# The order of expert dots and expert sums in a two-layer decoder step, and two stages of it taken out

## The diff under test

The two stages "early" and "lead" are taken out; their weights go to "vectors" and "last". `follow` no longer takes a stage's sums back when one of them would come ahead of its dots; instead `due` places each sum at its even time or behind the dot step that it needs, whichever is later. VectorE's sums wait for the weighted group.

```diff
@@ class Job
-        self.running, self.next = {}, {}
+        self.running, self.next, self.lead = {}, {}, None
...
-        return self.rush * max(0.0, t - self.now) / (self.goal - self.now) if self.goal > self.now else 0.0
+        when = self.rush * self.share(t)
+        if self.lead and t >= 1.0:
+            when = max(when, self.lead.rush * self.lead.share(self.arg.need(int(t))) + 1e-6)
+        return when
+
+    def share(self, t):
+        return max(0.0, t - self.now) / (self.goal - self.now) if self.goal > self.now else 0.0
@@ class Beside, follow
-        def due(lo, hi, step):
-            return (step - lo) / (hi - lo) if hi > lo else (0.0 if step <= hi else 9.0)
-
-        def ready(goal):
-            for v in range(int(job.now) + 1, int(goal) + 1):
-                if lead.arg.need(v) > lead.now and lead.rush * due(lead.now, lead.goal, lead.arg.need(v)) > due(job.now, goal, v) + 1e-9:
-                    return False
-            return True
-        while job.goal > job.now and not ready(job.goal):
+        job.lead = lead
+        while job.goal > job.now and lead.arg.need(int(job.goal)) > lead.goal:
             job.goal = max(job.now, float(int(job.goal - 1e-6)))
@@ sums_vector
+            if j % GROUP == 0 or E.on_pe[v - 1]:
+                dve.wait_ge(G.weighed, E.g0 + E.group(q, j) + 1)
@@ hybrid_step
-                order = ("lead", "last") if last else ORDER[1 - H.i]
+                order = ("last",) if last else ORDER[1 - H.i]
...
-                if H.late and not last:
-                    with stage(nc, G, "early", "early") as (block, sem):
-                        pass
-        with stage(nc, G, "lead", "lead") as (block, sem):
-            pass
@@ the plans
-ORDER = (("early", "vectors") + ORDER_FIRST, ...
+ORDER = (("vectors",) + ORDER_FIRST, ...
-PLAN_DOTS = ({"early": 14, "vectors": 8, "norm1": 5, "xbc": 30, "tokproj": 95, "ssd": 6, "ssmout": 2, "attn0": 12, "attn1": 18, "mix": 71,
-              "lead": 32, "last": 237, "last_rush": 0.85},
+PLAN_DOTS = ({"vectors": 22, "norm1": 5, "xbc": 30, "tokproj": 95, "ssd": 6, "ssmout": 2, "attn0": 12, "attn1": 18, "mix": 71,
+              "last": 1, "last_rush": 0.85},
```

More of the change, by code:

```diff
@@ L2833 @@
 ORDER_FIRST = ("norm1", "xbc", "tokproj", "ssd", "ssmout", "ssd", "ssmout", "qkv", "attn0", "qkv", "attn1", "mix", "norm2", "pscore", "route")
-ORDER = (("early", "vectors") + ORDER_FIRST, ORDER_FIRST[:3] + ("convst",) + ORDER_FIRST[3:7] + ("ssmst",) + ORDER_FIRST[7:])
+ORDER = (("vectors",) + ORDER_FIRST, ORDER_FIRST[:3] + ("convst",) + ORDER_FIRST[3:7] + ("ssmst",) + ORDER_FIRST[7:])
 ORDER_SAMPLE = ("mix", "norm2", "pscore", "route", "norm1", "xbc", "tokproj")
 PLAN_SAMPLE = {"mix": 160, "norm2": 12, "pscore": 68, "route": 82, "norm1": 3, "xbc": 50, "tokproj": 105}
-PLAN_DOTS = ({"early": 14, "vectors": 8, "norm1": 5, "xbc": 30, "tokproj": 95, "ssd": 6, "ssmout": 2, "attn0": 12, "attn1": 18, "mix": 71,
-              "lead": 32, "last": 237, "last_rush": 0.85},
+PLAN_DOTS = ({"vectors": 22, "norm1": 5, "xbc": 30, "tokproj": 95, "ssd": 6, "ssmout": 2, "attn0": 12, "attn1": 18, "mix": 71,
+              "last": 1, "last_rush": 0.85},
              {"norm1": 4, "xbc": 35, "tokproj": 60, "convst": 5, "ssd": 6, "ssmout": 2, "attn0": 15, "attn1": 15, "mix": 115})
```

## The program it belongs to

```python
def peer_ffn(xn, wq, keys, u, v):
    ...
    def one(xb):
        ...
        fv, fi = lax.top_k(cand, PEER_TOPK)
        eidx = jnp.take_along_axis(cidx, fi, axis=-1)
        g = jax.nn.softmax(fv, axis=-1)
        act = jax.nn.gelu(jnp.einsum('thkd,td->thk', u[eidx], xb).astype(jnp.float32), approximate=False)
        return jnp.einsum('thk,thkd->td', (g * act).astype(xb.dtype), v[eidx])
...
def layer_forward(x, pos, lw, conv_prefix, h0, paged):
    ...
    x = x + (mixed @ w_out).astype(x.dtype)
    x = x + peer_ffn(rms_norm(x, norm2_g), peer_wq, peer_keys, peer_u, peer_v).astype(x.dtype)
```

## The kernel as it stood

| | |
|---|---|
| time, median of 3 | 6118.93 us (6109.17 to 6125.71) |
| the profiled execution's own time | 6095.56 us |
| its span in the profile | 6093.8 us |
| busy: TensorE, VectorE, GpSimd, ScalarE | 74%, 59%, 41%, 19% of the span |
| moved | 1467.90 MB, mean 241 GB/s |
| gathers of `u` rows / `v` rows | 1024 / 1024 of prompt tiles |
| sums on TensorE / on VectorE | 3064 matmul records / 274 |

### Profiler output for the unedited kernel

How to read it: one execution, slowest core, us unless ns; L and a number is a source line. 1 busy time by engine, 2 the same in 40 slices (tenths; PEclk the granted TensorE clock), 3 DMA queues, 4 the chain that set the end, 5 groups by cost and what they waited for, 6 DMA issues and landing times. The chain is left out here.

```text
span 6093.8 us, 52161 instructions
## 1 busy us (share of the span) xinstructions
PE 4488.3 (74%) x16596; PEld 2712.1 (45%) x16596; DVE 3624.1 (59%) x8352; ACT 1143.9 (19%) x2862; POOL 2491.0 (41%) x2215
## 2 busy tenths in 40 slices
PE   6965982577878777469788777588777878547768
PEld 5344872453534555153444556273443566212223
DVE  4056437755656667676665767774566565854441
ACT  2022310111222111020222212111222201101111
POOL 0000010245433764436543444226433475377775
PEclk9965995788889988789898989799889989779999
DMA  3300740467565998679777976458666798599998
GB/s 128 112 17 19 260 146 0 158 232 258 180 213 183 381 336 302 205 269 373 264 234 247 390 271 227 130 181 306 206 205 202 266 394 315 187 351 409 395 377 306
DMA packets 574392, 1467.90 MB, mean 241 GB/s; under 512 B 59448, under 2 KB 250264, under 8 KB 567608
## 3 DMA queue, kind: packets, MB, share of 16 engines
q0 software_dynamic: 307200, 1115.82, 51.5%
q1 hardware_dynamic: 253960, 314.47, 15.3%
q10 hardware_dynamic: 12960, 34.26, 1.4%
HBM read 1418.60 MB, written 45.80 MB: 240 GB/s over the span
## 5 line engine op out<-in xcount | busy, mean ns | idle before, releaser
L2621 PE MATMUL bank<-vring,diag 128*128 128x512 f32 (+1 forms) x3064 | 1565.5, 649 | 474.7 <-ACT diag L2602 192.2
L2507 POOL DMA_INDIRECT uring<-in_peer_u,eidx x1024 | 1186.9, 1159 | 1227.3 <-DVE uring L2539 742.3
L2574 POOL DMA_INDIRECT vring<-in_peer_v,eidx x1024 | 1134.3, 1108 | 1336.7 <-PE bank L2621 935.1
L2539 DVE SCALAR_TENSOR_TENSOR uring<-uring,xr 128x1024 f32<-128x1024 f32 x1040 | 1263.9, 1222 | 585.2 <-DMA uring<-in_peer_u,eidx 540.0
L2621 PEld LDWEIGHTS bank<-vring,diag 128*128 128x128 f32 (+1 forms) x3064 | 572.8, 202 | 1279.7 <-issue 815.4
L634 PE MATMUL bank<-wt,xT 128*128 128x512 f32 (+3 forms) x1440 | 606.3, 580 | 90.1 <-DMA wt<-in_w_in 82.6
L2602 ACT ACTIVATE diag<-ident,wt 128x128 f32<-128x128 f32 x750 | 289.0, 398 | 1149.6 <-PE bank L2621 1034.1
L634 PEld LDWEIGHTS bank<-wt,xT 128*128 128x128 f32 (+1 forms) x1440 | 241.0, 178 | 444.1 <-issue 348.0
L2654 DVE SCALAR_TENSOR_TENSOR x_tok<-vring,wt,x_tok 128x1024 f32<-128x1024 f32 x274 | 356.7, 1302 | 90.8 <-DMA vring<-in_peer_v,eidx 76.8
L489 PE MATMUL bank<-xT,wx 128*128 128x264 f32 (+1 forms) x1536 | 371.6, 405 | 34.0 <-DMA wx<-in_w_in 33.8
L489 PEld LDWEIGHTS bank<-xT,wx 128*128 128x128 f32 x1536 | 307.7, 202 | 87.3 <-DMA wx<-in_w_in 34.1
(11 more groups left out here) (464 smaller groups left out, 5507.5 us busy)
## 6 DMA issues: line engine op xcount, KB each, us to landing
wt<-in_w_in SPq DMA_DIRECT2D x32, 2048.0 KB, 12.7
wx<-in_w_in SPq DMA_DIRECT2D x48, 1024.0 KB, 6.5
wm<-in_w_in SPq DMA_DIRECT2D x32, 1024.0 KB, 22.6
wm<-in_w_branch_a SPq DMA_DIRECT2D x32, 1024.0 KB, 15.4
wq<-in_peer_wq SPq DMA_DIRECT2D x32, 1024.0 KB, 9.0
tokm<-tout ACTq DMA_DIRECT2D x64, 256.0 KB, 4.6
s_h<-in_state_ssm SPq DMA_DIRECT2D x16, 1024.0 KB, 9.5
wm<-in_w_branch_b SPq DMA_DIRECT2D x16, 1024.0 KB, 13.4
```

The costliest lines, as they stand in the source:

```text
L2507: pool.indirect_dma_start(out=G.uring[:, K % UR, :], out_offset=None, in_=table, in_offset=bass.IndirectOffsetOnAxis(ap=E.tiles[q][3][:, j ...
L2539: dve.scalar_tensor_tensor(row, row, 1.0, G.xr[:, q % 2, :], ALU.mult, ALU.mult, accum_out=G.pre[:, q % 2, j:j + 1]).then_inc(G.dotted, 1)
L2574: pool.indirect_dma_start(out=G.vring[:, K % VR, :], out_offset=None, in_=table, in_offset=bass.IndirectOffsetOnAxis(ap=E.tiles[q][3][:, j ...
L2621: mm = pe.matmul(G.bank[6 + c][0:m, :], G.diag[:, R % DR, 0:m], G.vring[:, K % VR, c * BANK:(c + 1) * BANK], start=first, stop=last, skip_ ...
```

## Expected

It took the last stage to be bound by expert rows its two rings keep in flight. Blocks 50 us, less 10 for the start and 12 for merging, plus 1, made 29 us more: 6148 us, range 6112 to 6176.

## Measured

Slower: a run takes 0.65% more time than it did.

| | before | after |
|---|---|---|
| time, median | 6117.26 us (4 runs) | 6162.34 us (4 runs) |
| ratio of the times | | 1.0065, interval 1.0045 to 1.0085 |
| the profiled execution's own time | 6095.56 us | 6161.78 us |
| its span | 6093.8 us | 6159.9 us |
| early and vectors stages, first gather to the next stage | 2508.6 to 2587.2: 78.6 us | 2513.0 to 2584.9: 71.9 us |

The medians differ by 45 us. The ratio of the times, 1.0065, is a loss of 40 us, with an interval of 28 to 52 us (0.45% to 0.85%). Between the merged stage and the last stage after was 12 us shorter (2727.1 against 2739.4 us), with the same order of instructions, and ahead of the merged stage it was 4 us longer.

A forecast was written before the change was run, and what follows sets the result against it.

The forecast's parts named there:

- Only the last stage and the merged one (early and vectors in one) change: Whole kernel: no other stage has sums that come too early for their dots, so the order there stays.
- VectorE's new waits: Waits on VectorE find their semaphore already passed: under 3 us, entered in the sum as 1 us.
- A block of 16 dots and 16 sums takes 58 us: Start of the last stage: 31 us for sums, 18 us for dots, about 9 us to turn round.
- 9 to turn round: In each block of the last stage: about 9 us to turn round, of which 6.6 us is a landing.
- The blocks are gone near sum 90: Last stage: dots gain on sums by the 0.85 rush, so blocks shrink from 16 to 2 sums and end.
- The blocks cost 50 us: Last stage: blocks feeding one ring at a time lose 50 us together, 17 us for the first full block.
- The price of what they replace: Last stage: 32 rows with dots and sums mixed take 41 us, at 409 GB/s, 1.28 us a row.
- Starting with 13 dots instead of 32 gives back 10 us: Start of the last stage: fewer dots run alone before the first sums, some 10 us back.
- Merging the early and vectors stages saves 12 us: Middle of the kernel: vector loads overlap the first row landings, then 22 dots with 8 sums; about 12 us saved.
- In the last stage the kernel is bound by the rows that the two rings can keep in flight: Last stage: rows in flight set the rate, 409 GB/s with both rings, 312 dots alone, 273 sums alone.
- The last-stage net of the forecast: Last stage: 50 us lost to the blocks less 10 us back from the start with fewer dots alone.

## Afterwards

### Why the forecast came out as it did

The main cause: without the lead stage, the first sums of the last stage stand in GpSimd's list in blocks of up to 16 behind blocks of up to 16 dots, and GpSimd, which takes its list in order, then feeds one ring at a time. While sums alone move, TensorE's own work sets the pace (busy 28.53 of 31 us, 1.9 us a row) and VectorE stands; while dots alone move, TensorE stands for some 25 us. With both in turn a row takes 1.42 us. The last stage took 838.3 us, against 800.5 us with the lead stage put back alone and 802.2 us in a second profile of the kernel before (758.2 us in the first, at a rate that no other profile had). Spreading each group's sums over the next dots, with no lead stage, took away the whole loss (789.5 us, 0.9984 of before in time); letting the blocks go on to the end, by raising the dots' rush from 0.85 to 0.97, brought the stage from 838.3 to 946.6 us.

The forecast was 6148 us for 6162.34 us measured: 31 us above the median of before, where 45 were measured by the medians and 40 (28 to 52) by the ratio. Point by point:

- Only the last stage and the merged one (early and vectors in one) change. Held: the order of instructions differs nowhere else, and with the lead stage put back alone the ratio was 0.9989 (0.9973 to 1.0006). That kernel still has the merged stage and VectorE's new waits, for which the forecast had 1 us.
- A block of 16 dots and 16 sums takes 58 us. Held: 57.8 us in the trace, made up as said: 30.6 us with sum gathers (31 in the forecast) and 27.2 us with dot gathers (18 and 9 to turn round).
- The blocks are gone near sum 90, with 16, 13, 10, 8, 5 and 2 sums. Held but for one in each: the list of after has 16, 14, 11, 9, 6 and 3, and the last ends at sum 95.
- The blocks cost 50 us. Held in its sum: 49 us between the last stages of after and of the kernel with spread sums, which starts with the same dots (and 49 us between their medians). The price of what they replace was off, though. The forecast took 1.28 us for a row where both rings are fed, from a stretch at 409 GB/s; other executions and kernels had 1.42 us there (369 GB/s in after, 363 in the second profile of before). By that price a full block loses 12 us (57.8 less 32 x 1.42 = 45.4), not 17. The 59 sum rows that stand in the six blocks make 46 us by that price, an estimate in proportion; the forecast's own 54 rows at 17 us for 16 would make 57, and it had put 50. So the sum came out in part by luck, from a price too high and small blocks counted for less than their share. Against the kernel with the lead stage put back, after had lost 8 us at the 50th of the stage's 528 gathers, 40 at the 150th, 42 at the 200th and 43 at the 400th: the loss lies where the blocks are.
- Starting with 13 dots instead of 32 gives back 10 us. The runs fit it, but none shows it by itself: the kernel with spread sums took 789.5 us for the stage, 11 us less than with the lead stage put back and 13 less than the second profile of before, and its median of ten is 10 us below that of the kernel with the lead stage (6113.76 and 6123.46). These two kernels differ in the order behind the start too.
- Merging the early and vectors stages saves 12 us. This step failed. The merged stage took 71.9 us in after, and 71.8 to 73.6 us in the traces of the four other kernels that have it, against 78.6 and 75.9 us in the two profiles of before: 2 to 7 us saved. The loads did overlap the first landings, but the dots' own vector, `xr`, is loaded by SyncE behind its wait for all vector loads, so the first dot started 23 us after the first gather instead of 10. This is read from the traces and the code; no run issued `xr` first.
- In the last stage the kernel is bound by the rows that the two rings can keep in flight. This step was wrong, though the rates read from the windows served as prices all the same. With both in turn, GpSimd's own time and its fixed gaps between gathers fill 295.6 of 300 us in the first profile of before and 280.1 in the second. With dots alone it is GpSimd too: in 20 us of the lead stage (5360 to 5380) it was busy 16.23 us with 13 gathers, and all its idle time was the fixed gaps. With sums alone it is TensorE: busy 57.0 of 60 us near the end of before (6010 to 6070), with GpSimd waiting for it at each gather. A ring that holds GpSimd back shows only for moments, as 3.0 us in the 27 us of a block of dots.

The last-stage net of the forecast, 40 us, measured 36 to 38 us (838.3 against 802.2 and 800.5). With 2 to 7 us saved in the merged stage the traces give 29 to 36 us, and the times 40 us, 28 to 52. The two agree within the interval; the stretch between the two stages, with the same instructions, varied by 17 us from one trace to another.

### What to carry to other kernels

When two streams share one in-order issuing engine, the order in its list decides whether both rings are full: a "not before" rule that holds a group back and then lets it go at once makes blocks, and a block longer than the other stream's ring is time in which only one stream moves, at the pace of whatever engine that stream needs most. Spread the released items behind the release, one for each item of the other stream; here that made the head start of 32 dots unneeded. Price a mixed stretch from more than one execution: the rate read from one profile here (409 GB/s) was 10 to 13% above that of the others (363 to 371).

### What the runs showed of the hardware

A gather on GpSimd that begins while VectorE is at a dot takes longer. The second profile of before, timeline:

```profile
5599.95 1.23 DVE L2539 SCALAR_TENSOR_TENSOR uring<-uring,xr 128x1024 f32<-128x1024 f32 x1 [2.13 <-DMA uring<-in_peer_u,eidx]
5600.17 1.82 POOL L2507 DMA_INDIRECT uring<-in_peer_u,eidx  x1 [0.30 <-issue]
5602.30 0.94 POOL L2574 DMA_INDIRECT vring<-in_peer_v,eidx  x1 [0.31 <-issue]
5602.49 1.23 DVE L2539 SCALAR_TENSOR_TENSOR uring<-uring,xr 128x1024 f32<-128x1024 f32 x1 [1.30 <-DMA uring<-in_peer_u,eidx]
```

The first gather began 0.22 us into a dot and ended 0.81 us behind the dot's end (5601.99 against 5601.18), as if most of it had waited for that end; the second began ahead of a dot and took 0.94 us. Sorted so, between 5450 and 5750 us, the 117 gathers of the first profile that began outside a dot or in its last 0.15 us took 0.94 us in the mean, and the 111 of the second profile did too, none over 0.97; those that began earlier in a dot took 1.02 us in the mean in the first profile (117) and 1.24 us in the second (96). Each one of these 213 ended 0.81 or 0.82 us behind the dot's end, wherever in the dot it began. A dot isn't lengthened by a gather: the 120 and 92 dots that began during one took 1.23 us, as the others did. In the first profile dots and gathers kept a phase in which a gather meets only the end of a dot; it held for 340 us, at 409 GB/s. The lengthening accounts for 0.10 of the 0.16 us by which a gather with its gap was longer in the second profile. Why one profile has the good phase and the others don't was not found. The Trainium skill, page "SBUF — State Buffer", section "Who interferes with whom", says that a VectorE instruction with two SBUF inputs contends with a GpSimd instruction that reads SBUF; the page's section "Summary: rules for kernel authors" adds that the second one to issue is blocked until the first has finished. The dot has two SBUF inputs and the gather reads its row numbers from SBUF. The trace agrees where the dot comes first (1.82 us for 0.94). Where the gather comes first it doesn't: the dot at 5602.49 began 0.19 us into a gather and took its usual 1.23 us.

TensorE's granted clock fell with each block of dots. From 5424.7 to 5449.3 in after, between two blocks of sums, TensorE had no work, and the clock was at 0.57 of full speed in the mean; in 5432 to 5452 it was 0.50, the 1.2 GHz level. The first matmuls of a block of sums still ran at that level: the first seven (5391.6 to 5396.8) followed each other in 0.85 to 0.98 us, those from 5397.5 on in 0.43 us. By these rows the low clock costs some 3 us of the 57.8 us of a block pair, an estimate; no run measured it by itself.
